# Weights of a hybrid decoder layer laid out in blocks by the host, each partition's part in one piece

## The chip, the cores and the metric

The kernel runs on the 8 cores of one Trainium2 chip. Each core takes one of the 8 prompts (2048 tokens) and 16 of the 128 sampled sequences (4 tokens each, 64 tokens); all weights are given to every core, and no core talks to another. The metric is the device time of the slowest core, in microseconds (us).

On a core, TensorE (PE) multiplies, VectorE (DVE) and ScalarE (ACT) work elementwise, GpSimd (POOL) does small elementwise work and issues the DMAs that cast, and SyncE (SP) issues the other DMAs. 16 DMA engines carry the transfers of both.

## The reference

```python
xn = rmsnorm(h, norm_mix);  proj = xn @ w_in              # q, f, v, og, ca, cg: 512 columns each
forget = lb + (1 - lb) * sigmoid(f)
o, s_new = hgrn2_scan(silu(q), 1 - forget, v, log(forget), s0)
o_a = rmsnorm(o, hgrn_out_norm) * silu(og)
u = ca * sigmoid(cg);  z = causal_conv31([buf0, u]) + bias
o_b = silu(layernorm(z))
h = h + concat(o_a, o_b) @ w_out
xn2 = rmsnorm(h, norm_ffn)
h = h + (silu(xn2 @ w_ffn_gate) * (xn2 @ w_ffn_up)) @ w_ffn_down
gate = sigmoid(rmsnorm(h, norm_ple) @ w_ple_gate)
h = h + gate * (p @ w_ple_proj)
y = rmsnorm(h, norm_final)
```

One layer; D = 1024, FFN width 2816, weights in f32. The outputs are y and the recurrent and convolution states of prompts and samples.

## The kernel before

The program of each engine is written out by hand; semaphores order them (`W(name, ...)` is the point at which a named step is done, `Dm` the landing of a DMA). Tokens lie in 16 tiles of 128, four to a group, and one tile of the 64 sampled tokens. In the first part (to about 460 us) PE goes through four groups: the six blocks of the input projection in the order f, q, v, og, cg, ca, the recurrence, the convolution and, a group later, the output projection. The FFN's gate and up products begin inside that part and go on to about 687 us: `UNITS` walks six column blocks j of 512 (the last of 256), and for each the token columns and 128-wide pieces. Then come the down product and the PLE gate tile by tile, to the end.

Weights are cast from f32 to bf16 by the DMAs that load them, all of them issued by POOL. A weight matrix [1024, n] stands in DRAM row by row; `ksrc(w, c0, n)` views it as [128 partitions, 8, n], row = 128 k + p, so that each partition's part of a 512-column block is 8 runs of 2 KB, written into 8 runs of 1 KB that lie one behind the other. The tiles:

- `win` [128, 6, 8, 512]: the whole input projection. f comes in two halves of 256 columns (L510), the others in one DMA each (`load_in`, L499). POOL issues f after the first token tile has landed, q between the statistics of token tiles 1 and 2 (`rstd`, L516 and L518: mean square, then power -0.5), and v, og, cg, ca behind the statistics of tile 3.
- `wout` [128, 2, 8, 512] (L617): two DMAs, after group 0's convolution.
- `slots` (L557, `pair(j)`): gate and up weights of column block j, into slots 0 and 1 for even j, 2 and 3 for odd j; block 5 is 256 wide. Blocks 0 and 1 are issued when the input projection and the states leave their place free; j from 2 on when PE has done block j - 2.
- `wdn` (L658): the down weights, rows of 1024 columns; `wpps` (L662). Both stay as they are.
- `wpgs` [128, 2, 8, 512] (L665): the PLE gate, after block 4.

At the start SP loads token tiles 0 to 3; ACT sums the squares, POOL takes the power, DVE scales into `xtok` (L1835), PE transposes (L710), DVE multiplies the gain into `xnT` (L1676), and PE begins f when the fourth tile is there. SP's loads of token tiles 4 and 5 wait for the landing of cg, those of 6 and 7 for ca (L370, L373). In the FFN, PE does the gate tiles of a block's first three units and then their up tiles (`half`), so that the gate weights are wanted first.

Of the kernel before, what the change touches and what calls it, by code (L numbers as in the profile page):

```python
# [10 lines left out]
D = 1024  # L11
DFF = 2816
# [9 lines left out]
IN_ORDER = ("f", "q", "v", "og", "cg", "ca")  # L22
IN_COL = dict(q=0, f=512, v=1024, og=1536, ca=2048, cg=2560)

COLS = ((0, 512), (512, 512), (1024, 512), (1536, 288), (1824, 288))
PAIR_N = (4, 4, 4, 4, 4, 2)
# [23 lines left out]
class Count:  # L50
# [12 lines left out]
    def N(self, name, *key, n=1):  # L63

        sem = SEMAPHORE.get(name, name)
        self.now[sem] = self.now.get(sem, 0) + n
        self.value[(name,) + key] = (sem, self.now[sem])
        return self.of(sem), n
# [11 lines left out]
    def W(self, name, *key):  # L80

        if self.at is None:
            return self.of("counting"), 1
        sem, value = self.at[(name,) + key]
        return self.of(sem), value
# [26 lines left out]
def build_once(counts, places, places_t):  # L112
# [3 lines left out]
    N, Dm, W = C.N, C.D, C.W  # L116
    BASE = 16512

    def at(name, off, shape, dt):
        return nc.alloc_sbuf_tensor_at(name, shape, dt, offset=BASE + off)  # L120

    def din(name, shape):
        return nc.dram_tensor(name, shape, F32, kind="ExternalInput").ap()
# [4 lines left out]
    xp = din("xp", [2048, D]); xs = din("xs", [TS, D]); xsT = din("xsT", [128, 8 * TS])  # L128
    pp = din("pp", [16, 128, 256]); ps_ = din("ps", [128, 2 * TS])
    sh = din("sh", [NSEQ, 4, 128, 128]); sc = din("sc", [NSEQ, 30, 512])  # L130
    w_in = din("w_in", [D, 3072]); w_out = din("w_out", [D, D])
    wg = din("wg", [D, DFF]); wu = din("wu", [D, DFF]); wd_d = din("wd", [DFF, D])
    wpg_d = din("wpg", [D, D]); wpp_d = din("wpp", [256, D])
    vecs = din("vecs", [128, 64])
    convw = din("convw", [128, 4 * 31])
    convp = din("convp", [128, 4 * 4 * 8])
    nfin = din("nfin", [1, D])
# [10 lines left out]
    win = at("win", 0, [128, 6, 8, 512], BF16)  # L148
# [4 lines left out]
    wout = at("wout", 50176, [128, 2, 8, 512], BF16)  # L153
    wd = at("wdn", 50176, [128, 22, 1024], BF16)
# [40 lines left out]
    cwp = at("cwp", HID + 29568, [128, 128], F32)  # L195
# [36 lines left out]
    wpg = at("wpgs", 0, [128, 2, 8, 512], BF16)  # L232
    wpp = at("wpps", 99328, [128, 2, D], BF16)
# [4 lines left out]
    def const_at(name, shape, dt):  # L238
        size = int(np.prod(shape[1:])) * (4 if dt == F32 else 2)
        here = at(name, off[0], shape, dt)  # L240
        off[0] += (size + 31) // 32 * 32
        assert BASE + off[0] <= 229344, off[0]
        return here
# [11 lines left out]
    cw = const_at("cw", [128, 4, 31], F32)  # L255
# [18 lines left out]

    def ksrc(w, c0, n):
        return w.rearrange("(kc p) n -> p kc n", p=128)[:, :, c0:c0 + n]

    def slot_of(j, which):

        return half_slots[which] if j == 5 else slots[2 * (j % 2) + which]  # L280
# [212 lines left out]
    def pool(e):  # L493
# [2 lines left out]
            e.wait_ge(C.of("consts"), C.now["consts"])  # L496

        def load_in(name):
            e.dma_start(out=win[:, IN_ORDER.index(name), :, :], in_=ksrc(w_in, IN_COL[name], 512)).then_inc(*Dm("w_" + name))  # L499

        const(e.memset(ident_f[:], 1.0))
        const(e.affine_select(out=ident_f[:], in_=ident_f[:], pattern=[[-1, 128]], compare_op=ALU.is_equal, fill=0.0, base=0, channel_multiplier=1))
# [4 lines left out]
        e.wait_ge(*W("h_in0", 0))  # L507
        for b in range(2):
            sl = slice(256 * b, 256 * b + 256)
            e.dma_start(out=win[:, IN_ORDER.index("f"), :, sl], in_=ksrc(w_in, IN_COL["f"] + 256 * b, 256)).then_inc(*Dm("w_f%d" % b))  # L510

        def rstd(n, i, sig):

            r = rows(i)
            e.wait_ge(*sig)
            e.tensor_scalar(out=ss[:r, n, i:i + 1], in0=ss[:r, n, i:i + 1], scalar1=1.0 / D, scalar2=EPS, op0=ALU.mult, op1=ALU.add).then_inc(*N("ms", n, i))  # L516
            e.wait_ge(*W("ms", n, i))
            e.tensor_tensor(out=ss[:r, n, i:i + 1], in0=ss[:r, n, i:i + 1], in1=mhalf[:r, 0:1], op=ALU.pow).then_inc(*N("rs%d" % n, i))  # L518

        rstd(0, 0, W("ss0", 0))  # L520
        rstd(0, 1, W("ss0", 1))
        load_in("q")
        rstd(0, 2, W("ss0", 2))
        rstd(0, 3, W("ss0", 3))
        for name in ("v", "og", "cg", "ca"):
            load_in(name)
# [27 lines left out]

        def pair(j):
            for which, w in ((0, wg), (1, wu)):
                e.dma_start(out=slot_of(j, which)[:], in_=ksrc(w, 512 * j, 128 * PAIR_N[j])).then_inc(*Dm("w_slot%d" % (2 * (j % 2) + which), j))  # L557

        def rs_S(n):

# [7 lines left out]
        def rstd_o(i):  # L568
            e.wait_ge(*W("sso", i))
            e.tensor_scalar(out=sso[:, i, :], in0=sso[:, i, :], scalar1=1.0 / 128, scalar2=EPS, op0=ALU.mult, op1=ALU.add).then_inc(*N("ms", "o", i))  # L570
            e.wait_ge(*W("ms", "o", i))
            e.tensor_tensor(out=sso[:, i, :], in0=sso[:, i, :], in1=mhalf[:, 0:4], op=ALU.pow).then_inc(*N("rso", i))

        def zb(g, c):
            e.wait_ge(*W("z", g, c))
            e.wait_ge(*W("nk", g, 3))
            e.tensor_copy(out=lnzb[:, c, :], in_=z[:, c, :]).then_inc(*N("zb", g, c))

        def z_scaled(g, c):
            e.wait_ge(*W("rs_ln", g))  # L580
            e.wait_ge(*W("z_sub", g, c))
            e.tensor_tensor(out=z[:, c, :], in0=z[:, c, :], in1=lnA[:], op=ALU.mult).then_inc(*N("z_rs_p", g, c))

        def u_tail(g):
            e.wait_ge(*W("cv_ps", g, 3))
            e.tensor_copy(out=u[:, :, 0:30], in_=u[:, :, 512:542]).then_inc(*N("u_tail", g))
# [5 lines left out]
        for g in range(NG):  # L592
            i0 = 4 * g - 4
            if g < 3:
                e.wait_ge(*W("edge", g, 3))
                e.tensor_copy(out=elm[:, g + 1, :, 0:1], in_=elm[:, g, :, 4:5]).then_inc(*N("elm0", g + 1))
            if g:
                rstd(1, i0, W("ss1", i0))
                rstd(1, i0 + 1, W("ss1", i0 + 1))
                rstd_o(4 * g)  # L600
                rstd_o(4 * g + 1)
                rstd(1, i0 + 2, W("ss1", i0 + 2))
                zb(g, 0)
                rstd_o(4 * g + 2)
                rstd_o(4 * g + 3)
                zb(g, 1)
                rstd(1, i0 + 3, W("ss1", i0 + 3))
            else:
                for c in range(4):
                    rstd_o(c)  # L610
                zb(g, 0)
                zb(g, 1)
            zb(g, 2)
            zb(g, 3)
            if g == 0:
                for j in range(2):
                    e.dma_start(out=wout[:, j, :, :], in_=ksrc(w_out, 512 * j, 512)).then_inc(*Dm("w_out%d" % j))  # L617
            if g < 3:
                u_tail(g)
            if g < 2:  # L620
                rstd(0, 4 * g + 8, W("ss0", 4 * g + 8))
                rstd(0, 4 * g + 9, W("ss0", 4 * g + 9))
            if g == 2:
                e.wait_ge(*W("inS_ps", "q"))
                pair(0)
            if g == 3:
                z_scaled(g, 2)
                z_scaled(g, 3)
            if g < 2:
                rstd(0, 4 * g + 10, W("ss0", 4 * g + 10))  # L630
                rstd(0, 4 * g + 11, W("ss0", 4 * g + 11))
            if g == 1:
                rstd(0, 16, W("ss0", 16))
# [4 lines left out]
        e.wait_ge(*W("xn1", 16))  # L638
        e.wait_ge(*W("ss1", 15))
        pair(1)  # L640

        for h in H4:
# [5 lines left out]
        for j in (2, 3):  # L648
            e.wait_ge(*W("ff_ps1", LAST_OF[j - 2]))
            pair(j)  # L650
            if j == 2:

                e.wait_ge(*W("st16", 1))
                e.wait_ge(*W("xn2T", 16))
                for s in range(3):
                    e.wait_ge(C.of("h1_out%d" % s), C.last("h1_out%d" % s))
                for b, (k0, k1) in enumerate(((0, 8), (8, 16), (16, 22))):
                    e.dma_start(out=wd[:, k0:k1, :], in_=wd_d.rearrange("(kc p) n -> p kc n", p=128)[:, k0:k1, :]).then_inc(*Dm("w_d%d" % b))  # L658
# [3 lines left out]
        e.dma_start(out=wpp[:], in_=ksrc(wpp_d, 0, D)).then_inc(*Dm("w_pp"))  # L662
        e.wait_ge(*W("ff_ps1", LAST_OF[4]))
        for j in range(2):
            e.dma_start(out=wpg[:, j, :, :], in_=ksrc(wpg_d, 512 * j, 512)).then_inc(*Dm("w_pg%d" % j))  # L665

        def load_p(i):
            if i < 4:
# [1543 lines left out]
    block.scalar(act)  # L2212
    block.vector(dve)
    block.gpsimd(pool)
    block.tensor(pe)
    es.close()
# [3 lines left out]
def build():  # L2220
    _, counted, banks, turns = build_once(None, None, None)
    nc, again, _, _ = build_once(counted.value, banks.now, turns.now)
    assert again.value == counted.value
    return nc
# [58 lines left out]
```

## Time and profile before

| | us |
|---|---|
| time, median of 3 runs | 938.41 (938.17 to 939.91) |
| the profiled execution's own time | 938.96 |
| its span, first to last instruction, slowest core | 937.3 |
| spans of the eight cores | 931.0 to 937.3 |
| PE busy | 889.8 (95%) |
| DVE / ACT / POOL busy | 435.7 / 384.0 / 164.1 |
| POOL's DMA queue | 29632 packets, 29.40 MB |
| SP's DMA queue | 40409 packets, 68.33 MB |

The page is that of the slowest core, core 7. Its span is 1.66 us shorter than the execution's time. Weights go through the queue called q0 (software_dynamic), SP's transfers through q1. Megabytes are those written, so a weight counts in bf16, at half of what is read. "Share" is the time that a queue's packets took of the time of 16 engines; packets overlap in an engine, so that it can be over 100%. "To landing" is counted from the start of the issue.

### The profile page before, as it was taken

Reading aid. Unit: us, or ns where it says so; the run is one execution under the profiler, and the core shown is the slowest. Engines: PE = TensorE matmul, PEld = TensorE weight load, DVE = VectorE, ACT = ScalarE, POOL = GpSimd, SP = SyncE. Lnnn points to the kernel's source line nnn. Section 1 sums busy time; section 2 is a strip of 40 time slices with the busy share of each in tenths; the row PEclk is TensorE's granted clock in tenths of the full one; section 3 lists DMA queues with packets and bytes.
Section 4 is the critical chain, followed back from the end, with each engine's and each line's share of the span. In section 5 each row is a group of like instructions: output and inputs, shape, how many; then the busy total and the mean of one; then the engine's idle time right before and its main releaser. Section 6 shows DMA issues by size and latency. Waiting matters only on the chain.

```text
span 937.3 us, 17021 instructions; the slowest of 8 cores (931.0 to 937.3 us)
## 1 busy us (share of the span) xinstructions
PE 889.8 (95%) x5791; PEld 461.2 (49%) x5791; DVE 435.7 (46%) x670; ACT 384.0 (41%) x679; POOL 164.1 (18%) x289
## 2 busy tenths in 40 slices
PE   3999989999898999999999999999999999999996
PEld 1444445445444544444674654646454444444463
DVE  3365587386645655589312221122113444444445
ACT  2574766594566446554321111211122233333323
POOL 5412203101300221323020000100011122121111
PEclk9999999999999999999999999999999999999998
DMA  9955638405746583952179960230630231331311
GB/s 185 157 150 129 109 75 243 145 9 140 208 54 134 164 235 111 172 161 80 57 104 172 152 91 1 36 55 1 90 101 25 73 96 57 87 97 48 96 60 57
DMA packets 70124, 98.81 MB, mean 105 GB/s; under 512 B 4363, under 2 KB 53131, under 8 KB 70025
## 3 DMA queue, kind: packets, MB, share of 16 engines
q1 hardware_dynamic: 40409, 68.33, 25.3%
q0 software_dynamic: 29632, 29.40, 22.3%
q8 instruction: 50, 0.82, 0.4%
q14 instruction: 33, 0.27, 0.1%
HBM read 100.83 MB, written 27.13 MB: 137 GB/s over the span
## 4 chain that ended last, share of the span: by engine, by line
PE 79%; DVE 7%; issue 5%; ACT 4%; DMA 3%; POOL 1%; SPq 0%; DVEq 0%; ACTq 0%; POOLq 0%
PE pg L872 32%; PE pg L1155 16%; PE pg L728 9%; PE pg L1181 6%; PE pg L845 4%; PE pg L726 2%; PE pg L760 2%; DMA x2s<-x2st 2%; PE pg L1189 1%; DMA hst<-xp 1%; PE pt L710 1%; ACT L L1241 1%; PE pt L1172 1%; PE pg L1164 1%; ACT junk L1240 1%
## 5 line engine op out<-in xcount | busy, mean ns | idle before, releaser
L872 PE MATMUL pg<-xn2T,slot 128*128 128x512 bf16 (+1 forms) x1600 | 289.1, 342 | 0.0
L872 PEld LDWEIGHTS pg<-xn2T,slot 128*128 128x128 bf16 x1600 | 155.3, 98 | 129.3 <-issue 4.1
L1983 DVE TENSOR_TENSOR hid<-hid,pg 128x512 bf16<-128x512 bf16 (+1 forms) x110 | 65.3, 594 | 208.7 <-PE pg L872 201.2
L1155 PE MATMUL pg<-wdn,hid 128*128 128x512 bf16 x704 | 156.7, 379 | 0.0
L1240 ACT ACTIVATE hid<-pg 128x512 bf16<-128x512 f32 (+1 forms) x110 | 57.2, 521 | 219.3 <-PE pg L872 219.2
L1155 PEld LDWEIGHTS pg<-wdn,hid 128*128 128x128 bf16 x704 | 68.3, 98 | 79.3
L516 POOL TENSOR_SCALAR ss<-ss 128x1 f32<-128x1 f32 (+1 forms) x65 | 23.3, 358 | 378.4 <-ACT junk L1240 192.2
L728 PE MATMUL pg<-xnT_odd,win 128*128 128x512 bf16 x256 | 61.1, 394 | 8.2 <-ACT og L1240 6.6
L728 PE MATMUL pg<-xnT_even,win 128*128 128x512 bf16 x256 | 60.7, 394 | 2.6 <-DVE xnT_even L1676 1.5
L1181 PE MATMUL pg<-wpgs,xn3T 128*128 128x512 bf16 x256 | 62.1, 387 | 0.0
L2120 DVE TENSOR_TENSOR hd<-hd,pg 128x512 f32<-128x512 f32 x32 | 22.0, 688 | 82.3 <-PE pg L1155 77.4
L845 PE MATMUL pg<-wout,cat 128*128 128x512 bf16 x256 | 56.4, 379 | 0.0
L728 PEld LDWEIGHTS pg<-xnT_odd,win 128*128 128x128 bf16 x256 | 24.9, 101 | 40.7 <-issue 15.7
L2136 DVE TENSOR_TENSOR yb<-yb,pg 128x512 f32<-128x512 f32 x32 | 21.9, 687 | 46.3 <-ACT yb L1240 46.3
L728 PEld LDWEIGHTS pg<-xnT_even,win 128*128 128x128 bf16 x256 | 25.3, 101 | 35.2 <-issue 9.2
L1240 ACT ACTIVATE yb<-pg 128x512 f32<-128x512 f32 x33 | 19.6, 596 | 54.4 <-PE pg L1181 52.0
L1181 PEld LDWEIGHTS pg<-wpgs,xn3T 128*128 128x128 bf16 x256 | 25.1, 99 | 30.2 <-issue 1.6
L518 POOL TENSOR_TENSOR ss<-ss,mhalf 128x1 f32<-128x1 f32 (+1 forms) x65 | 37.4, 575 | 10.0 <-POOL ss L516 0.8
L845 PEld LDWEIGHTS pg<-wout,cat 128*128 128x128 bf16 x256 | 24.8, 98 | 28.9
L710 PE MATMUL pt<-ident_b,xtok 128*128 128x128 bf16 (+1 forms) x264 | 20.7, 229 | 17.6 <-DVE xtok L1835 16.4
L1240 ACT ACTIVATE xn<-hd 128x1024 bf16<-128x1024 f32 x16 | 16.9, 1057 | 46.9 <-DVE hd L2120 46.9
L760 PE MATMUL pg<-u,diag 128*32 128x512 bf16 x512 | 30.6, 380 | 1.2 <-DVE hst L1734 1.1
(252 smaller groups left out, 1105.8 us busy)
## 6 DMA issues: line engine op xcount, KB each, us to landing
u<-uds SPq DMA_DIRECT2D x64, 135.0 KB, 3.8
hst<-xp SPq DMA_DIRECT2D x16, 512.0 KB, 5.7
h1s<-hst SPq DMA_DIRECT2D x16, 512.0 KB, 4.6
hd<-h1s SPq DMA_DIRECT2D x16, 512.0 KB, 4.5
yp<-yb SPq DMA_DIRECT2D x15, 512.0 KB, 3.0
xst<-xp SPq DMA_DIRECT2D x11, 512.0 KB, 7.2
win<-w_in POOLq DMA_DIRECT2D x5, 1024.0 KB, 23.5
slot<-wg POOLq DMA_DIRECT2D x5, 1024.0 KB, 12.9
```

The costliest lines, as they stand in the source:

```text
L516: e.tensor_scalar(out=ss[:r, n, i:i + 1], in0=ss[:r, n, i:i + 1], scalar1=1.0 / D, scalar2=EPS, op0=ALU.mult, op1=ALU.add).then_inc(*N("ms ...
L518: e.tensor_tensor(out=ss[:r, n, i:i + 1], in0=ss[:r, n, i:i + 1], in1=mhalf[:r, 0:1], op=ALU.pow).then_inc(*N("rs%d" % n, i))
L710: ins = e.transpose(out=pk[:, k * r:(k + 1) * r], in_=xtok[:r, at_, k * 128:(k + 1) * 128], identity=ident_b[:r, :r])
L728: ins = e.matmul(bk[:], lhsT=w[:, k, 128 * n:128 * n + 128], rhs=xnT_of(g)[:, k, :], start=(k == 0), stop=(k == 7))
L760: ins = e.matmul(bk[32 * b:32 * b + 32, :], lhsT=diag[:, c, 8 * b + m, :], rhs=u4[:, c % 2, b, 4 * m:4 * m + 512], start=(m == 0), stop=(m ...
L845: ins = e.matmul(bk[:], lhsT=lhs, rhs=wout[:, half, k, :], start=(k == 0), stop=(k == 7))
L872: ins = e.matmul(bk[:, :cn], lhsT=w[:, k, 128 * n:128 * n + 128], rhs=xn2T[min(col, 3)][:, k, c0 - 512 * min(col, 3):c0 - 512 * min(col, 3 ...
L1155: ins = e.matmul(bk[:], lhsT=hid[:, k, tok(i)], rhs=wd[:, k, 512 * half:512 * half + 512], start=(k == 0), stop=(k == 21))
L1181: ins = e.matmul(bk[:], lhsT=xn3T[:, i % 2, k, :], rhs=wpg[:, half, k, :], start=(k == 0), stop=(k == 7))
L1240: return e.activation(out=out, in_=in_, func=func, scale=scale, **more)
L1983: e.tensor_tensor(out=h_, in0=h_, in1=B.at(("ff", k_, 1))[:, :cn], op=ALU.mult).then_inc(*N("hid", k_))
L2120: e.tensor_tensor(out=hd[i % 4][:r, sl], in0=hd[i % 4][:r, sl], in1=B.at(("dn", i, half))[:r, :], op=ALU.add).then_inc(*N("h2", i, half))
```

## The change

The host no longer passes w_in, w_out, the FFN's gate and up weights and the PLE gate as they are, but as rows of 524288 numbers, one for each block of 512 columns (six for w_in, gate and up, two for w_out and the PLE gate), ordered within a row as partition, k, column. `blk(w, b, first, n)` views a piece of a row as [128, 8, n] and takes the place of `ksrc` in the DMAs. f's row is written as two halves of 256 columns, one behind the other; the last block of gate and up is 256 wide and fills half its row. wd and wpp are left. No tile, no instruction other than the source of these DMAs and no order changes. The host's work is not in the time.

```diff
-    w_in = din("w_in", [D, 3072]); w_out = din("w_out", [D, D])
-    wg = din("wg", [D, DFF]); wu = din("wu", [D, DFF]); wd_d = din("wd", [DFF, D])
-    wpg_d = din("wpg", [D, D]); wpp_d = din("wpp", [256, D])
+    w_in = din("w_in", [6, 524288]); w_out = din("w_out", [2, 524288])
+    wg = din("wg", [6, 524288]); wu = din("wu", [6, 524288]); wd_d = din("wd", [DFF, D])
+    wpg_d = din("wpg", [2, 524288]); wpp_d = din("wpp", [256, D])
...
     def ksrc(w, c0, n):
         return w.rearrange("(kc p) n -> p kc n", p=128)[:, :, c0:c0 + n]
+
+    def blk(w, b, first, n):
+
+        return w[b, 1024 * first:1024 * (first + n)].rearrange("(p k n) -> p k n", p=128, k=8)
...
-            e.dma_start(out=win[:, IN_ORDER.index(name), :, :], in_=ksrc(w_in, IN_COL[name], 512)).then_inc(*Dm("w_" + name))
+            e.dma_start(out=win[:, IN_ORDER.index(name), :, :], in_=blk(w_in, IN_ORDER.index(name), 0, 512)).then_inc(*Dm("w_" + name))
...
-            e.dma_start(out=win[:, IN_ORDER.index("f"), :, sl], in_=ksrc(w_in, IN_COL["f"] + 256 * b, 256)).then_inc(*Dm("w_f%d" % b))
+            e.dma_start(out=win[:, IN_ORDER.index("f"), :, sl], in_=blk(w_in, 0, 256 * b, 256)).then_inc(*Dm("w_f%d" % b))
...
-                e.dma_start(out=slot_of(j, which)[:], in_=ksrc(w, 512 * j, 128 * PAIR_N[j])).then_inc(*Dm("w_slot%d" % (2 * (j % 2) + which), j))
+                e.dma_start(out=slot_of(j, which)[:], in_=blk(w, j, 0, 128 * PAIR_N[j])).then_inc(*Dm("w_slot%d" % (2 * (j % 2) + which), j))
...
-                    e.dma_start(out=wout[:, j, :, :], in_=ksrc(w_out, 512 * j, 512)).then_inc(*Dm("w_out%d" % j))
+                    e.dma_start(out=wout[:, j, :, :], in_=blk(w_out, j, 0, 512)).then_inc(*Dm("w_out%d" % j))
...
-            e.dma_start(out=wpg[:, j, :, :], in_=ksrc(wpg_d, 512 * j, 512)).then_inc(*Dm("w_pg%d" % j))
+            e.dma_start(out=wpg[:, j, :, :], in_=blk(wpg_d, j, 0, 512)).then_inc(*Dm("w_pg%d" % j))
...
+    def blocks(w, starts, widths):
+        out = np.zeros((len(starts), 524288), np.float32)
+        for b, (c0, ws) in enumerate(zip(starts, widths)):
+            at = 0
+            for n in ws:
+                out[b, at:at + 1024 * n] = f(w)[:, c0:c0 + n].reshape(8, 128, n).transpose(1, 0, 2).reshape(-1)
+                at += 1024 * n
+                c0 += n
+        return out
```

## Rows read from the trace of the kernel before

**Rows 1.** The page: its heading, busy time of each engine, and the weights' queue.
```profile
span 937.3 us, 17021 instructions; the slowest of 8 cores (931.0 to 937.3 us)
PE 889.8 (95%) x5791; PEld 461.2 (49%) x5791; DVE 435.7 (46%) x670; ACT 384.0 (41%) x679; POOL 164.1 (18%) x289
q0 software_dynamic: 29632, 29.40, 22.3%
```

**Rows 2.** Waits of PE: line, what it waited for, us in all, times, longest.
```profile
PE pt L710 <- DVE xtok L1835: 16.4, 5, 9.4
PE pg L728 <- ACT og L1240: 7.8, 4, 3.9
```

**Rows 3.** Timeline of PE, 0 to 112 us: start, length, line, operands, count.
```profile
19.72 16.13 PE L728 MATMUL pg<-xnT_even,win 128*128 128x512 bf16 x64 [1.48 <-DVE xnT_even L1676]
35.69 13.98 PE L726 MATMUL pg<-win,xnT_even 128*128 128x512 bf16 x64
...
59.32 3.62 PE L728 MATMUL pg<-xnT_even,win 128*128 128x512 bf16 x16
```

**Rows 4.** Timeline of POOL, 0 to 70 us, columns as in rows 3.
```profile
5.41 2.02 POOL L510 DMA_DIRECT2D win<-w_in  x2 [3.04 <-DMA hst<-xp]
11.99 1.40 POOL L499 DMA_DIRECT2D win<-w_in  x1
13.46 0.18 POOL L516 TENSOR_SCALAR ss<-ss 128x1 f32<-128x1 f32 x1
...
15.65 3.66 POOL L499 DMA_DIRECT2D win<-w_in  x4
```

**Rows 5.** Timelines of ACT, then DVE, 0 to 112 us.
```profile
12.07 0.19 ACT L1240 ACTIVATION_READ_ACCUMULATOR junk<-hst 128x1 f32 x1
...
12.81 1.22 DVE L1676 TENSOR_TENSOR xnT_even<-pt,vec 128x1024 bf16<-128x1024 bf16 x1
14.53 0.75 DVE L1835 TENSOR_SCALAR xtok<-hst,ss 128x1024 bf16<-128x1024 f32 x1 [0.51 <-POOL ss L518]
...
16.33 0.75 DVE L1835 TENSOR_SCALAR xtok<-xst,ss 128x1024 bf16<-128x1024 f32 x1
```

**Rows 6.** Timeline of POOL, 260 to 700 us.
```profile
473.48 0.89 POOL L557 DMA_DIRECT2D slot<-wu  x1
...
688.15 2.16 POOL L672 DMA_DIRECT2D pT<-pp  x4 [26.50 <-PE pg L872]
```

**Rows 7.** DMA issues at 12.0, 15.6, all L499, 473.5 us: us to landing.
```profile
win<-w_in POOLq DMA_DIRECT2D x1, 1024.0 KB, 14.1
win<-w_in POOLq DMA_DIRECT2D x1, 1024.0 KB, 18.2
...
DMA to landing us min/median/max: 14.1/23.5/37.2
...
slot<-wu POOLq DMA_DIRECT2D x1, 1024.0 KB, 19.0
```

**Rows 8.** Timeline of SP: the load that stands behind the landing of cg.
```profile
46.86 0.92 SPq L325 DMA_DIRECT2D xst<-xp  x2
```

**Rows 9.** Weights' queue from 9, 20, 274, 500, 664 us: packets, MB, share.
```profile
q0 software_dynamic: 12, 0.01, 4.5%
...
q0 software_dynamic: 3911, 3.94, 113.2%
...
q0 software_dynamic: 1304, 1.32, 103.8%
...
q0 software_dynamic: 1710, 3.44, 106.0%
...
q0 software_dynamic: 1577, 1.60, 113.4%
```

**Rows 10.** Timeline of ACT, 484 to 500 us.
```profile
492.91 0.60 ACT L1240 ACTIVATE hid<-pg 128x512 bf16<-128x512 f32 x1 [1.13 <-PE pg L872]
```

**Rows 11.** Busy us of each engine, clock and DMA share, 270 to 290 us.
```profile
270.00:290.00 20.00, 16.80 (x105) 7.76 (x103) 15.24 (x26) 16.75 (x39) 0.76 (x1) 1.00 0.99 158
```

More of the change, by code:

```diff
@@ L2262 @@
     cwp = np.ascontiguousarray(taps.reshape(8, 4, 4, 4, 32).transpose(1, 4, 2, 3, 0)).reshape(128, 128)
-    shared = dict(convp=cwp, w_in=f(w_in[0]), w_out=f(w_out[0]), wg=f(w_ffn_gate[0]), wu=f(w_ffn_up[0]), wd=f(w_ffn_down[0]),
-                  wpg=f(w_ple_gate[0]), wpp=f(w_ple_proj[0]), vecs=vecs, convw=cw, nfin=f(norm_final).reshape(1, D))
+    def blocks(w, starts, widths):
[7 more added lines that the diff above has]
+        return out
+    shared = dict(convp=cwp, w_in=blocks(w_in[0], [IN_COL[n] for n in IN_ORDER], [(256, 256)] + 5 * [(512,)]),
+                  w_out=blocks(w_out[0], (0, 512), 2 * [(512,)]),
+                  wg=blocks(w_ffn_gate[0], range(0, DFF, 512), 5 * [(512,)] + [(256,)]),
+                  wu=blocks(w_ffn_up[0], range(0, DFF, 512), 5 * [(512,)] + [(256,)]), wd=f(w_ffn_down[0]),
+                  wpg=blocks(w_ple_gate[0], (0, 512), 2 * [(512,)]), wpp=f(w_ple_proj[0]), vecs=vecs, convw=cw, nfin=f(norm_final).reshape(1, D))
     in_maps = []
```

## The prediction

> **What bounds the kernel now.** I read the page first: PE is busy 889.8 of 937.3 us, 95% [rows 1]. A change that gives PE no less to do can win only the other 47.5 us, and only where PE stands because of what the change touches. The second view is who PE waits for. The two largest lines are 16.4 us for token tiles on their way to the transposes and 7.8 us for ScalarE's og [rows 2]; no line of that view, down to 0.2 us, names a weight tile. So the weights are always there in time, and the question is by how much. That takes the third set of views: when each load is issued, how long it takes to land, and when PE first wants it.
>
> On this core, the slowest:
> - q: issued at 11.99 [rows 4], 14.1 us to landing [rows 7], so 26.1. PE starts f at 19.72 and has f and q done in 16.13 us [rows 3], so q begins near 27.8: 1.7 us to spare.
> - v: 15.65 + 18.2 = 33.85 [rows 4, 7]; wanted at 35.69 [rows 3]: 1.84 us.
> - og: the median of the five, 23.5 us, from about 16.6 [rows 4, 7]: 40.1. Wanted halfway through the 13.98 us of v and og, 42.7 [rows 3]: 2.6 us.
> - cg: SP stands until it has landed and goes on at 46.86 [rows 8]; wanted at 35.69 + 13.98 = 49.67 [rows 3]: 2.8 us.
> - ca: the fourth of those four issues, near 18.4, + 37.2 = 55.6 [rows 4, 7]; wanted at 59.32 [rows 3]: 3.7 us.
> - the up weights of column block 2, in the FFN: 473.48 + 19.0 = 492.48 [rows 6, 7]. PE does three gate tiles first; ScalarE takes the third at 492.91 [rows 10], and the first up tile follows: 0.4 us. This is the tightest.
>
> PE has no gap there. Earlier landings win nothing at these six places; later ones cost as soon as the margin is used.
>
> **The change, part by part.**
> *Fewer, longer pieces in the weights' queue.* 21 of the loads (five of w_in, two of w_out, twelve of wg and wu, two of the PLE gate) now read 16 KB a partition in one run (8 KB for the last two of wg and wu) and write 8 KB (4 KB) in one run. Before, each wrote 1024 pieces of 1 KB (512 B in those two). If both runs are taken as one piece it is 128, and 21 x 896 = 18,816 of the 29,632 packets of that queue [rows 1] go. The two halves of f keep 256-column pieces on the write side, so I count them as they were.
>
> What a packet costs: from 20 to 45 us, 3911 packets took 113.2% of 16 engines, 25 x 16 x 1.132 / 3911 = 116 ns for 1 KB written. From 500 to 520 us, where wd writes 2 KB pieces, 20 x 16 x 1.06 / 1710 = 198 ns [rows 9]. A line through the two is 34 ns and 82 ns a KB, so 8 KB would be 690 ns instead of 8 x 116 = 928, a quarter less. That is one end: the 24.4 us from the first packets (9 to 10 us, rows 9) to the landing of v become 18. The other end is a loss, since no row shows 8 KB pieces: the slowest stretch, 274 to 284 us, moved 1.32 MB in 10 us, 132 GB/s, against 3.94 / 25 = 158 [rows 9], 19% more time. I take a gain of a tenth, as wd's 3.44 MB in 20 us, 172 GB/s [rows 9], is the nearest row of longer pieces. On the path it is worth nothing: every margin above grows.
>
> *POOL's issue time.* POOL writes out the pieces. Four w_in loads of 1024 pieces take 3.66 us, 0.915 each [rows 4]; four p tiles, 256 pieces each, take 2.16 us, 0.54 each [rows 6]. That is 0.49 ns a piece, so 128 pieces cost 0.48. Only one issue is on the path: q, 1.40 us at 11.99, stands on POOL between the second and third token statistics. The third's sum is out at 12.07 + 0.19 = 12.26 [rows 5], but POOL turns to it at 13.46 [rows 4]; VectorE scales the tile at 14.53, after 0.51 us of waiting for POOL, and the fourth at 16.33 [rows 5], and PE's f begins behind it. The 1.40 is 0.49 over the others (it follows f's two at once); I keep that and take 0.48 + 0.49 = 0.97: 0.43 us saved. VectorE is free at 12.81 + 1.22 = 14.03 [rows 5], so 0.50 is the most that can be used; zero is the least. I take 0.4. Then PE starts 0.4 us earlier, and v's margin falls to 1.4 if its load is no faster. The next thing late is the same chain, VectorE between two tiles.
>
> The Trainium skill puts descriptor generation down as small and variable, with many descriptors possible before the cost shows (DMA: Bandwidth & Descriptors, Anatomy of one DMA, SWDGE path). By that the 0.4 us would be 0 and the time 938.4; the difference of 0.54 and 0.915 speaks against it here.
>
> *The other issues* (wout, the pairs, the PLE gate) shorten too, but POOL waits for PE or ScalarE behind them; I cost them at nothing. Its constants come some 1.7 us earlier; no one waits for them.
>
> *SP's transfers* share the 16 engines with the weights. Longer packets could hold them up or, as the weights are gone sooner, let them in sooner. SP's x tiles 4 to 7 wait for cg and ca, so they come earlier, but ScalarE takes them behind its own cg work. Cost nothing, bounded in the rivals.
>
> **The sum.** This execution took 938.96 us, 1.66 of it outside the span; less 0.4 is 938.6. It lies 0.55 over the median of the runs, 938.41, so the median becomes 938.0. About 0.2%, 1.9 us, is what a measurement of this kernel can tell from no change.
>
> **The rivals.**
> *The pieces stay cut* (each side in runs of 512 columns, as the programs write them): only the addresses differ. Same packets, same issues, 938.4. For: nothing in the trace shows a piece over 4 KB in this queue. Against: both sides are one run.
>
> *Faster, by the transfers that share the engines.* In 270 to 290 us, where the first gate and up pair loads beside SP's reloads, PE works only 16.80 of 20 us [rows 11]. If all 3.2 us came from transfers held up there, 938.0 - 3.2 = 934.8; half of it 936.4. Against: the view of waits puts the largest wait of that kind, 3.9 us, on ScalarE's og [rows 2], which follows PE's f and q through logarithms and exponentials, not a transfer. For: that chain is fed by things that start a little earlier.
>
> *Slower, by a weight stream that runs slower in long runs.* Place: q to ca at the start, and the up weights at 492. Price at the 19% of the slow stretch: up weights 15 us of stream (19.0 less some 4 to the first packet) x 0.19 = 2.9, less 0.4: 2.5. v 24.4 x 0.19 = 4.6, less 1.8: 2.8. og, cg and ca then add 0.5, 1.2 and 0.6, each being behind v by its longer stream less its margin and what PE has lost already. Together 7.6: 938.0 + 7.6 = 945.6. It decides from about a tenth: there the up weights cost 1.1, v 0.6, cg 0.5, so 940.2. Against: wd's longer pieces are faster, not slower [rows 9].
> The Trainium skill tells of HBM copies that lose up to half their rate when the pitch from partition to partition is a large power of two (DMA: Bandwidth & Descriptors, Latency and other measured facts). The new pitch is 16 KB, far below the 512 KB at which its figures begin, but a power of two where w_in's was 12 KB; by it this rival's time could come about. The PLE gate, whose pitch is 4 KB, moved 1.60 MB in 10 us [rows 9], 160 GB/s, no less than w_in; so I leave it the smallest chance.
>
> **How the numbers follow.** My forecast, 938.0: 0.55. Pieces uncut, 938.4: 0.13. Faster: 0.19. Slower: 0.13. The forecast's own range is 937.0 to 939.0: issue from 0 to 0.5, and half a microsecond for which core is slowest (931.0 to 937.3 now, rows 1). For 8 in 10 I go to 936.0, short of the farther half of the faster case, and to 940.5, short of the farther part of the slower one. Faster by over 0.2% is that case, 0.19; slower by as much is that rival without its near end, 0.11; within 0.2% is the rest, 0.70.
>
> **What would show it.** Right: the weights' queue with some 10,800 packets, a mean of several KB in the w_in stretch; q issued in about 1 us and the others in half; q, v, og, cg and ca landing earlier, SP's load behind cg before 45 us; PE's f near 19.3; no weight among PE's waits; PE's FFN stretch as full as now. Wrong: a wait on win or slot in PE's view, L516's third statistic no earlier, or PE's gap in 270 to 290 us closed. A slower stream would show first in the up weights near 492 us.

## The result, and the profile after

| | before | after |
|---|---|---|
| time, median of four executions each | 938.80 us | 946.17 us |
| lowest to highest | 938.17 to 939.91 | 944.55 to 947.66 |
| profiled execution | 938.96 | 945.89 |
| spans of the cores | 931.0 to 937.3 | 934.3 to 944.3 |

The ratio is 1.0077, with a 95% interval of 1.0057 to 1.0097: the medians lie 7.4 us apart, where 938.0 and at most 940.5 were forecast. In some executions the cores of one die run at a lower granted clock and the time is some per cent longer; the times and ratios below leave these out. Core 2 is now the slowest. The page's heading, engines and the weights' queue, which answer to [rows 1]:

```profile
span 944.3 us, 16936 instructions; the slowest of 8 cores (934.3 to 944.3 us)
PE 885.8 (94%) x5706; PEld 461.8 (49%) x5791; DVE 435.8 (46%) x670; ACT 383.9 (41%) x679; POOL 156.9 (17%) x289
q0 software_dynamic: 10816, 29.40, 20.4%
```

The pieces are as long as intended: 29632 packets have become 10816, 18,816 fewer. (85 matmul records are missing after, 5706 of 5791, so PE's two busy times are not to be set against each other.) POOL's issues at the start are shorter too; its timeline on core 2, columns as in [rows 3], answers to [rows 4]:

```profile
11.62 1.02 POOL L503 DMA_DIRECT2D win<-w_in  x1
12.71 0.18 POOL L520 TENSOR_SCALAR ss<-ss 128x1 f32<-128x1 f32 x1
...
14.90 2.60 POOL L503 DMA_DIRECT2D win<-w_in  x4
```

PE's f follows at 18.96 on this core, 0.62 us earlier than on it before (19.58). Of this, 0.38 is the shorter issue of q (1.02 us, 1.40 before). The other 0.24 is none of the change: the first token tile landed earlier in this execution, so that POOL came to q at 11.62 instead of 11.86. All of the loss, and these 0.6 us on top, lies behind the start. Where, is told by the first matmul of each stage on PE's timelines, subtracted from stage to stage and averaged over the eight cores (core 2 in brackets):

| stretch on PE | before, us | after, us | change, us |
|---|---|---|---|
| start to f of group 0 | 19.02 (19.58) | 18.43 (18.96) | -0.59 (-0.62) |
| to v and og of group 1 | 82.12 (81.73) | 83.35 (81.87) | +1.22 (+0.14) |
| to the first output projection | 36.69 (36.62) | 37.34 (39.38) | +0.65 (+2.76) |
| to the first gate product | 190.91 (192.37) | 190.57 (192.17) | -0.34 (-0.20) |
| to the sample tile's output projection | 122.79 (122.99) | 127.86 (129.82) | +5.07 (+6.83) |
| to the first down product | 232.92 (232.86) | 232.91 (233.08) | 0 (+0.22) |
| to the end | 249.51 (249.86) | 249.22 (248.98) | -0.29 (-0.88) |

Most of it lies in the fifth stretch, some 330 to 460 us, on every core; a part in the third, though not on every core (1, 5 and 7 are 0.5 to 0.7 us shorter there). The second stretch is longer on three cores only, and core 2, which sets the end, is not one of them (last section). PE's waits on core 2 name what is new, beside [rows 2]:

```profile
PE pg L732 <- ACT og L1244: 9.8, 4, 4.7
PE pg L917 <- DMA hist<-sc: 5.1, 1, 5.1
```

`hist` is the convolution history of the samples. SP loads it in four DMAs of 240 KB (`load_hist`, L430) into two buffers, so the third and fourth can only go out when PE has transposed the first and second (`hist_ps`), and PE wants them some 9 us later. The wait was 0 to 0.2 us before; it is 2.6 to 5.1 us after, on all eight cores. PE's timeline on core 2 around it:

```profile
391.75 3.63 PE L876 MATMUL pg<-xn2T,slot 128*128 128x512 bf16 x16
400.49 1.03 PE L917 MATMUL pg<-ident_f,hist 120*128 120x120 f32 x4 [5.12 <-DMA hist<-sc]
401.31 5.36 PE L876 MATMUL pg<-xn2T,slot 128*128 128x512 bf16 x15
```

And its busy us and clock in two windows there (as [rows 11]; the clock is the third figure from the end):

```profile
396.00:401.00 5.00, 0.51 (x3) 0.54 (x4) 0.23 (x1) 3.00 (x11) 0.00 (x0) 0.70 0.96 259
401.00:407.00 6.00, 5.94 (x23) 2.85 (x23) 0.81 (x2) 1.97 (x2) 0.00 (x0) 0.68 0.46 114
```

PE stands 5.12 us. Its granted clock, 1.00 (2.4 GHz) until then, falls while it stands and lies at 0.68 over the 6 us behind, part of them at 0.50 (1.2 GHz). Matmuls of 3.63 / 16 = 227 ns take 5.36 / 15 = 357 ns: 15 x 130 ns = 1.95 us more, and hist's own transposes 1.03 instead of 0.60. The clock fell like this on six of the eight cores; on cores 4 and 7, which stood 3.1 and 2.6 us, it did not. On core 2 wait (0.20 of it there before) and clock come to 5.12 - 0.20 + 1.95 + 0.43 = 7.3 us, against 6.83 in the table.

What runs there on the queues, first SP's timeline on core 2, then POOL's:

```profile
378.11 3.29 SPq L449 DMA_DIRECT2D shp<-Y  x4
386.23 5.47 SPq L435 DMA_DIRECT2D hist<-sc  x2
```
```profile
380.08 0.64 POOL L561 DMA_DIRECT2D slot<-wg  x1
380.73 0.55 POOL L561 DMA_DIRECT2D slot<-wu  x1
```

Pair 1, the gate and up weights of column block 1, goes out at 380. In the same microseconds SP has its stores of the prompts' states (`shp`, 4 x 64 KB) and then hist on the same 16 engines. The two queues from 384 to 396 us on core 2 (packets, MB, share), before:

```profile
q0 software_dynamic: 1417, 1.43, 94.6%
q1 hardware_dynamic: 424, 0.52, 15.7%
```

and after:

```profile
q0 software_dynamic: 222, 1.69, 93.2%
q1 hardware_dynamic: 220, 0.10, 4.3%
```

After, the engines take on average one packet of each queue in turn, 222 against 220; a turn takes 12 x 16 / 222 = 0.86 us, nearly all of it the weights' 8 KB. SP's packets here are some 0.5 KB each (0.10 MB / 220), and their number has halved. Before, 3.3 weight packets of 1 KB went by for each of SP's, and an SP packet came through every 12 x 16 / 424 = 0.45 us. The weights gained 18% (1.69 against 1.43 MB) that nobody waits for; SP's queue fell from 0.52 to 0.10 MB. Hist was issued 1.87 us later in the execution after, at 386.23 instead of 384.36, so the same 12 us do not hold quite the same work. Counted over 9 us from that issue SP's queue moved 0.32 MB before and 0.08 after on core 2 (0.25 to 0.33 and 0.08 to 0.28 on the eight cores). The hist that PE waits for landed 14.12 us after its issue (7.9 before), by the chain that ended last:

```profile
102.89 14.58 DMA xst<-xp
...
386.23 14.12 DMA hist<-sc
```

The first of these lines is the same in the third stretch. `wout` is issued at 99.03, SP's loads of token tiles 10 and 11 at 102.89. Tile 10 takes 14.6 us to landing (9.0 before), and ScalarE, whose first step on such a tile is the sum of squares, now waits for it:

```profile
117.61 1.06 ACT L1244 ACTIVATE junk<-xst 128x1024 bf16<-128x1024 f32 x1 [4.17 <-DMA xst<-xp]
```

The og that PE needs is in ScalarE's program behind it. PE's timeline on core 2 at that og, before and then after:

```profile
122.35 5.05 PE L728 MATMUL pg<-xnT_odd,win 128*128 128x512 bf16 x16 [2.72 <-ACT og L1240]
```
```profile
123.87 5.81 PE L732 MATMUL pg<-xnT_odd,win 128*128 128x512 bf16 x16 [4.72 <-ACT og L1244]
```

The wait grows by 2.00 us and the 16 matmuls behind it take 0.76 us longer: 2.76, the table's number for the third stretch of this core.

### The profile page after: what moved, and what is told of

Its sections match the earlier page's. It is cut to its first block, busy times and chain, and to the rows that moved or that the text cites. A ratio compares the mean times of both kernels' runs of the same rounds, so it can differ in the third digit from the quotient of the medians.

```text
span 944.3 us, 16936 instructions; the slowest of 8 cores (934.3 to 944.3 us)
## 1 busy us (share of the span) xinstructions
PE 885.8 (94%) x5706; PEld 461.8 (49%) x5791; DVE 435.8 (46%) x670; ACT 383.9 (41%) x679; POOL 156.9 (17%) x289
## 3 DMA queue, kind: packets, MB, share of 16 engines
q0 software_dynamic: 10816, 29.40, 20.4%
## 4 chain that ended last, share of the span: by engine, by line
PE 78%; DVE 6%; DMA 5%; issue 5%; ACT 4%; POOL 1%; SPq 0%; DVEq 0%; ACTq 0%; POOLq 0%
PE pg L876 31%; PE pg L1159 16%; PE pg L732 10%; PE pg L1185 6%; PE pg L849 3%; PE pg L730 2%; PE pg L764 2%; DMA xst<-xp 2%; DMA hist<-sc 1%; PE pg L1193 1%; PE pt L714 1%; DMA x2s<-x2st 1%; DMA hst<-xp 1%; PE pt L1176 1%; DVE hst L1738 1%
## 5 line engine op out<-in xcount | busy, mean ns | idle before, releaser
L732 PE MATMUL pg<-xnT_even,win 128*128 128x512 bf16 x248 | 57.9, 387 | 3.3 <-DVE xnT_even L1680 1.5
```

The costliest lines, as they stand in the source:

```text
L732: ins = e.matmul(bk[:], lhsT=w[:, k, 128 * n:128 * n + 128], rhs=xnT_of(g)[:, k, :], start=(k == 0), stop=(k == 7))
```

## The experiments

The theory: long weight pieces hold up SP's transfers where someone waits for them (pair 1 for hist, wout for the token tiles). The rivals: the addresses of the new layout (the memory reads them worse), or the timing alone (PE arrives earlier, and the clock falls by itself).

**One place undone at a time.** The changed kernel, with pair 1, wout, or both read from the old layout (`wg0`, `wu0` and `w_out` are then passed as the kernel before has them):

```diff
-                e.dma_start(out=slot_of(j, which)[:], in_=blk(w, j, 0, 128 * PAIR_N[j])).then_inc(*Dm("w_slot%d" % (2 * (j % 2) + which), j))
+                e.dma_start(out=slot_of(j, which)[:], in_=ksrc((wg0, wu0)[which], 512 * j, 512) if j == 1 else blk(w, j, 0, 128 * PAIR_N[j])).then_inc(*Dm("w_slot%d" % (2 * (j % 2) + which), j))
...
-                    e.dma_start(out=wout[:, j, :, :], in_=blk(w_out, j, 0, 512)).then_inc(*Dm("w_out%d" % j))
+                    e.dma_start(out=wout[:, j, :, :], in_=ksrc(w_out, 512 * j, 512)).then_inc(*Dm("w_out%d" % j))
```

> The changed kernel with one part undone: gate and up weights of column block 1 (the pair that loads from about 380 us) again from the row-by-row matrices, in pieces of 1 KB; all other weights in blocks. Theory A (turns): while a weight load and SP's loads share the 16 engines, an engine takes one packet of each queue in turn, so each SP packet costs one 8 KB weight packet; the history tiles stand behind the stores of the prompt state (4 x 128 packets, 32 an engine) and so behind the whole pair. Then undoing this pair alone takes away PE's wait for hist (5.1 us on the slowest core) and the slow clock behind it (about 1.7 us): 939.5 to 941.5, with what the output weights cost still there. Theory B (a change of timing lets PE's clock fall in places, no DMA is its cause): no change beyond 1 us, 945 to 947. Theory C (the new addresses, not the length of the pieces, slow DRAM): like A for this run.

Pair 1 as before (e1): 939.10 us, ratio 1.0006 (0.9996 to 1.0015), a little under what was expected. PE's wait for hist is at most 0.5 us on any core. ScalarE's for the token tiles stays, and its og with it; PE's and ACT's waits on the slowest core, 6:

```profile
PE pg L732 <- ACT og L1244: 9.9, 4, 4.8
```
```profile
ACT junk L1244 <- DMA xst<-xp: 5.6, 2, 4.2
```

> The changed kernel with the output projection's weights alone as before. Theory A: token tile 10, which ScalarE waited for up to 4.2 us beside this load, lands in time; PE's wait for og behind it falls from 4.7 to about 2.7 us; 1.5 to 3 us back, 943.5 to 945, and PE's wait for hist stays near 5 us. Theory B: no change. Theory C: like A.

wout as before (e2): the mirror image, on the slowest core of the profiled execution (944.44 us, the only one of six that can be compared, so there is no ratio):

```profile
PE pg L732 <- ACT og L1244: 7.8, 4, 3.9
PE pg L917 <- DMA hist<-sc: 4.5, 1, 4.5
```

> The changed kernel with both of them as before: the pair of block 1 and the output projection. The input projection, the other pairs and the PLE gate stay in blocks. Theory A: both losses are gone and the earlier start (0.4 to 0.8 us) stays: 937 to 939, at most as long as the kernel before. Theory B: 945 to 947. If neither, a third loss lies in the input projection's or the other pairs' blocks.

Both as before (e3): 937.87 us, ratio 0.9994 (0.9984 to 1.0005). No wait for hist on any core, ScalarE's for the tiles 0.8 us at most, og 7.8 or 7.9 and 3.9 as in [rows 2]. So four of the 21 loads carry the loss: the two of pair 1 nearly all of it (from 1.0077 to 1.0006). The two of wout are seen in the waits; in the time they come to 939.10 - 937.87 = 1.2 us, which is not clear of noise, as the intervals overlap. One reason that it is so little: with wout in blocks (e1) the third stretch is 1.7 us longer on average than before, but the fourth is 1.2 us shorter. The other 17 loads in long pieces cost nothing that can be told here. (On one core of e3 PE once waited 0.9 us for a tile of `win`.)

**Pair 1 alone.** The kernel before, with this one pair in blocks:

```diff
-                e.dma_start(out=slot_of(j, which)[:], in_=ksrc(w, 512 * j, 128 * PAIR_N[j])).then_inc(*Dm("w_slot%d" % (2 * (j % 2) + which), j))
+                e.dma_start(out=slot_of(j, which)[:], in_=blk((wg1, wu1)[which], 0, 0, 512) if j == 1 else ksrc(w, 512 * j, 128 * PAIR_N[j])).then_inc(*Dm("w_slot%d" % (2 * (j % 2) + which), j))
```

> The kernel before with one part of the change alone: gate and up weights of column block 1 in blocks, pieces of 8 KB; everything else as before. Theory A: PE's wait for hist comes up, 3 to 5 us on most cores, with the slow clock behind it; 943 to 946. If the loss needs the other parts of the change (an earlier start of the pair, the state of the DMA rings), it is under 941.

(e8) 943.84 us, ratio 1.0054 (1.0034 to 1.0075). Two loads of the whole kernel, 2 MB of 29.4, make it 5 to 6 us slower, and the wait for hist is back, 4.1 to 5.1 us on the eight cores (core 2):

```profile
PE pg L917 <- DMA hist<-sc: 5.1, 1, 5.1
```

With e1 this leaves nothing of the theory of timing alone: all that PE does up to 380 us is the same program as before, and the loss is there.

**The length of a piece, at the same layout.** Eight unused numbers behind every run of 512, 1024 or 2048 keep the DMA from joining them; the tiles are written in pieces of 1, 2 or 4 KB, otherwise the order in memory is that of the change. P stands for the 512-column runs in a piece, 1, 2 or 4 (the programs have the numbers), and the tile is viewed in the same pieces:

```diff
     def blk(w, b, first, n):
+        if n == 512:
+            return w[b, 0:128 * (8 // P) * (512 * P + 8)].rearrange("(p a m) -> p a m", p=128, a=8 // P)[:, :, 0:512 * P]
```

> The changed kernel with its new layout kept, but 8 unused numbers behind each 512 in DRAM, so that a 512-column block is again read in pieces of 2 KB and written in pieces of 1 KB, each partition's pieces still one behind the other (f's halves and block 5 stay as in the changed kernel). Theory A (an SP packet waits one weight packet a turn, so the length of the pieces decides): history tile 2 lands about 8.7 us after its issue as in the kernel before, PE's wait for hist is under 0.5 us, POOL's issues take 0.9 us again: 937.5 to 939.5. Theory C (the new addresses are the cause): as the changed kernel, 944 to 947.

> As the last, with pieces of 2 KB written (two of the eight 512-column runs together). Theory A: a turn of SP's queue costs about 0.3 us, as with 1 KB, where two to three weight packets went by in each turn; 8 turns 2.4 us; PE's wait for hist under 0.7 us; 937.5 to 940. Theory C: 944 to 947.

> As the last, with pieces of 4 KB written. Theory A: a turn of about 0.45 us, 8 turns 3.6 us against 7.1 with 8 KB and 2.5 with 1 KB; history tile 2 lands about 10 us after its issue, PE's wait for hist 0.5 to 2 us: 938.5 to 942, between the kernel before and the changed one. Theory C: 944 to 947.

| pieces | ratio (95%) | PE's wait for hist, by core |
|---|---|---|
| 1 KB (e5) | 1.0002 (0.9990 to 1.0014) | 0 to 0.8 us |
| 2 KB (e6) | 1.0005 (0.9993 to 1.0017) | 0 to 1.5 |
| 4 KB (e7) | 1.0057 (1.0036 to 1.0078) | 1.5 to 8.4 |
| 8 KB (the change) | 1.0077 (1.0057 to 1.0097) | 2.6 to 5.1 |

The queues from 384 to 396 us, for 1 KB (core 2):

```profile
q0 software_dynamic: 1487, 1.50, 90.7%
q1 hardware_dynamic: 517, 0.62, 18.9%
```

for 2 KB (core 2):

```profile
q0 software_dynamic: 744, 1.49, 84.9%
q1 hardware_dynamic: 457, 0.45, 15.7%
```

and for 4 KB (core 4, its slowest):

```profile
q0 software_dynamic: 412, 1.62, 87.5%
q1 hardware_dynamic: 373, 0.31, 11.9%
```

Weight packets for one of SP's, averaged over this stretch: 2.9, 1.6, 1.1 and, with 8 KB, 1.0. With 1 and 2 KB more than one weight packet goes by for one of SP's, some 3 KB in all, and SP's queue keeps most of its bytes; with 4 KB and more it is about one for one, and one is a long one. The addresses are refuted as a cause: the 16 KB pitch stays in 15 of the 17 loads of e3 (block 5's two have 8 KB), which loses nothing, and is gone in the 4 KB kernel (16,448 bytes with the unused numbers), which loses.

How long hist is held shows when its landing is set against that of the pair's up weights. With 1 KB pieces (the kernel before, e1, e3, e5) hist lands 5.6 to 8.6 us ahead of them on every core, with 2 KB 5.0 to 6.7 us ahead. With 8 KB (the change, e8) it lands 0.2 to 0.9 us behind them on all eight cores: it is through only when the pair is. The 4 KB kernel lies between: 1.2 to 4.8 us ahead on seven cores, 0.2 us behind on core 4. There the up weights were issued at 378.15 and took 22.5 us, to 400.65; PE's transposes of hist began at 400.97, after 8.4 us of waiting.

Two expectations missed here. With 2 KB PE waited up to 1.5 us, where under 0.7 was expected, without a loss in the time. The 4 KB kernel was expected between 938.5 and 942 and took 943.04 (its profiled execution, 946.09, is the longest of four): with half the time a turn I had expected about half the loss. On core 4 SP's small packets, some 512 for the four stores (4 x 64 KB at 0.5 KB), needed as many turns as the pair has pieces (2 x 1 MB / 4 KB = 512), and hist stood behind them. Its first packet came 7.4 us after its issue. That can be the reason on this core. On the other seven the first packet came after 4.1 to 5.2 us, hardly later than in the kernel before, and PE waited 1.5 to 5.4 us all the same; why so long stays open.

The Trainium skill says that each DMA engine goes round the queue rows that have work and drains a whole packet of one before it turns to the next (DMA: Bandwidth & Descriptors, Queues, rings and completion order). The traces agree with the turns: 222 packets against 220. For a packet it gives some 9 to 17 descriptors; if a piece is a descriptor, the traces show fewer for one of SP's packets, 1.0 to 3.3.

**The order of SP's queue.** If hist only stood behind the stores, it would help to issue it ahead of them:

```diff
+        load_hist(2)
+        load_hist(3)
         for h in H4:
             e.wait_ge(*W("Yout", h))
             e.dma_start(out=shp[h], in_=Y[:, h, :]).then_inc(*Dm("shp_out"))
-        load_hist(2)
-        load_hist(3)
```

> The changed kernel, all blocks kept, with one change of order on SP: the loads of history tiles 2 and 3 ahead of the four stores of the prompt state. Theory A: history tile 2 no longer stands behind 32 small packets an engine; its own 8 packets an engine take 8 turns of about 0.8 us and it lands near 395 us, when PE wants it: the wait of 5.1 us falls under 1.5, and the time to 940 to 942.5, with the output weights' loss still there. If the history load is slow by itself beside the weights (B or C), PE's wait stays over 3 us and the time over 944.

(e4) 944.85 us, ratio 1.0066 (1.0044 to 1.0089), and the wait is still 2.0 to 4.4 us: more than I expected, so the order is only a small share of it. Core 3's queues from 392 to 394 us, and the chain's line for hist:

```profile
q0 software_dynamic: 31, 0.25, 107.9%
q1 hardware_dynamic: 29, 0.06, 8.7%
```
```profile
385.68 13.16 DMA hist<-sc
```

Again one for one, now with hist's own 2 KB packets (0.06 MB / 29). 240 KB are 120 of them, 7.5 on an engine, at 2 x 16 / 31 = 1.03 us a turn: 7.7 us. From 386 to 388 us SP's queue moves nothing and from 388 to 390 two packets, so some 4 us lie between the issue and the first packet. Together 12, and 13.2 measured. Those 4 us are no part of the loss: in the kernel before they are 3.8 to 4.9 on the eight cores, here 3.6 to 4.2. What grew is the time from hist's first packet to its landing, 3.6 to 5.0 us before and 7.3 to 9.4 here. Beside 8 KB pieces, hist is late by itself. In the changed kernel it stood behind the stores on two cores, 2 and 3: its first packet came 10.7 us after the issue there, after 3.4 to 5.9 us on the other six.

**The start alone, and what can be kept.** The kernel before with the input projection in blocks; and the changed kernel with pair 1 and wout as before and hist ahead of the stores (the edits of e1, e2 and e4 together). The first of the two:

```diff
-            e.dma_start(out=win[:, IN_ORDER.index(name), :, :], in_=ksrc(w_in, IN_COL[name], 512)).then_inc(*Dm("w_" + name))
+            e.dma_start(out=win[:, IN_ORDER.index(name), :, :], in_=blk(w_in, IN_ORDER.index(name), 0, 512)).then_inc(*Dm("w_" + name))
...
-            e.dma_start(out=win[:, IN_ORDER.index("f"), :, sl], in_=ksrc(w_in, IN_COL["f"] + 256 * b, 256)).then_inc(*Dm("w_f%d" % b))
+            e.dma_start(out=win[:, IN_ORDER.index("f"), :, sl], in_=blk(w_in, 0, 256 * b, 256)).then_inc(*Dm("w_f%d" % b))
```

> The kernel before with the input projection alone in blocks; wout, gate, up and PLE gate as before. Theory (8 KB pieces hurt only where small transfers of SP that someone waits for share the engines with them): at the start SP's token tiles 0 to 3 have landed before q, v, og, cg and ca go out, so nothing is held up; POOL's issue of q is some 0.4 us shorter, PE's f starts at 18.9 to 19.4 us (before 19.6 to 19.7), no wait for hist, and the time is 937.5 to 939, ratio 0.998 to 1.001. The rival (the start carries part of the loss, because PE reaches a stretch of lower granted clock there when it starts earlier): 940 or more, with PE's milestones at v late by 2 us or more on the slowest core.

(e9) 937.93 us, ratio 0.9993 (0.9982 to 1.0004). PE's f begins at 17.6 to 18.5 us, 1.0 us earlier on average than before and earlier than expected, but v and og of group 1 begin 0.9 us later on average (102.0 against 101.1): on six cores the stretch between took over 83 us. The rival was right that the start gives something back in this profile, and wrong on the price: the time does not reach 940. One core (5) waited 2.1 us for hist in the profiled execution (940.80 us) although pair 1 has its 1 KB pieces: the margin there is small without the change too.

> The changed kernel with wout and pair 1 (blocks 1 of gate and up) as before, and SP's loads of hist 2 and 3 ahead of its stores of shp: what is left of the change where it hurts no one, plus a shorter queue before hist. Theory: no wait for hist over 0.5 us, PE's f starts near 19.2, time 936.5 to 939, ratio 0.997 to 1.001, since nearly all that the order could take away was already gone without the long pieces. The rival (the order is worth something of its own, half a microsecond per core or more, as hist then comes before the convolution needs it on every core): ratio below 0.998.

(e10) 937.12 us, ratio 0.9987 (0.9975 to 1.0000): within what was expected, at the edge of being faster and not separable from the kernel before, 0.2% being what can be told. No version is faster than the kernel before for certain.

## Why the prediction was wrong

- *What bounds the kernel, and the margins.* Right in that no weight is among PE's waits after. "Every margin above grows" did not hold on the core for which it was worked out: averaged over the eight cores v's went from 0.9 to 2.0 us, but on core 7 it fell from 1.84 to 0.9, as PE comes to v 1.35 us earlier (34.34) and v lands only 0.4 us earlier (33.46). SP's load behind cg, forecast before 45 us, goes out at 45.70 on core 2 and 46.44 on core 7. On core 2 the up weights of block 2 land 15.7 us after their issue, 18.6 before.
- *Fewer, longer pieces.* Right in number: some 10,800 were forecast, 10,816 came. The price of a packet was right too: from 20 to 45 us core 2 moves 564 packets in 100.6% of 16 engines, 25 x 16 x 1.006 / 564 = 713 ns for packets mostly of 8 KB, for which the line gave 690. In rate that is 4.10 against 3.91 MB on the same core before, 5% where a tenth was taken: half the size, with nothing on the path hanging on it.
- *POOL's issue time.* q took 1.02 us (0.97 forecast), 0.38 less than before, and f's start gained as much from it (0.4 forecast); the rest of the 0.6 us is the first token tile's landing. The other four took 0.65 each (0.48 forecast). Right in kind, but no gain is seen at the end: e9's 0.9993 has 1 in its interval.
- *The other issues, cost nothing.* True of POOL's time on them. It is not true of the transfers that they start, as the next point says.
- *SP's transfers.* This is the step that failed. I wrote that longer packets could hold them up or let them in sooner, and set the cost at nothing. The 690 ns of a packet stood in the same part; I used it for the weights' own rate and not for what the other queue has to wait between two of its packets. Measured on core 2, SP's queue fell to a fifth (0.52 to 0.10 MB in 12 us) beside pair 1. On the eight cores that costs 2.6 to 5.1 us of waiting for hist, and on core 2 1.95 + 0.43 = 2.4 us more by the lower clock behind it. At wout it costs perhaps 1.2 us more.
- *Where it could hurt.* I worked out margins for six weight loads and none for SP's. Hist's could be read from the trace before: on core 7 it was issued at 385.68, took 8.7 us, and PE turned to it at 394.67, which leaves 0.3 us, less than the 0.4 that was called the tightest; on two cores PE already waited 0.2 us.
- *The rivals.* "Pieces stay cut" did not happen. "Faster, by the transfers that share the engines" named the right place, the shared engines, with only a gain priced. "Slower" put the loss into the weight stream itself, at q to ca and the up weights, 945.6 in all; the time came out near that number for another reason, and the stream was faster, not slower. A pitch of 16 KB, a power of two, cost nothing here: e3 keeps it in 15 loads at a ratio of 0.9994. The loss for large powers of two that the Trainium skill tells of (DMA: Bandwidth & Descriptors, Latency and other measured facts) did not show at this pitch.

## What to carry to other kernels

Where two DMA queues share the engines as here, the length of a piece is also the time that the other queue's small packets wait (0.86 us a turn with 8 KB, 0.45 with 1 KB): before pieces of 4 KB or more are written, list every transfer of the other queues in the same microseconds, with its margin, as one does for the load itself. Pieces of 1 to 2 KB cost nothing in the time here (1.0002 and 1.0005), and neither did 8 KB pieces where nobody waited for the other queue (e3). The load that paid most was one that can be issued only when its buffer is freed, close to its use.

## What was not expected of the hardware

- The turns. With pieces of 1 to 2 KB the weights' queue got 1.6 to 3.3 packets for one of SP's, some 3 KB; with 4 and 8 KB 1.1 and 1.0. With 8 KB pieces (the change, e8) hist landed only when the pair was through. The step in the time is not in proportion to the length: 1.0005 at 2 KB, 1.0057 at 4 KB, 1.0077 at 8 KB.
- A wait of PE cost more than its length: behind 5.12 us of standing, 15 matmuls took 5.36 us instead of 3.4.
- In the stretch from f to v of group 1, PE's granted clock falls to 0.50 near 75 us on some cores. Busy us of each engine and clock on core 5 of the kernel with the input projection alone in blocks:

```profile
75.00:80.00 5.00, 4.46 (x11) 1.61 (x12) 3.82 (x12) 1.79 (x3) 2.82 (x6) 0.50 0.92 200
```

It costs 2 to 4 us of that stretch (85.8 us on this core, 81.8 on it before). The stretch took over 83 us on one core of the profile before, three after, two with 1 KB pieces, eight with 2 KB, five with pair 1 alone and six with the input projection alone. In all these profiles the clock falls there on every core over 83 us and on no other. The kernel with pair 1 alone has the old start and shows it as well, so it is not tied to the start's new layout; what decides it stays open.
